# Neighbourhood attention of a four-layer network: values products turned onto column halves, the gate folded in per pair of heads, and the first gate projection moved ahead of the second queries and keys

## The chip, the cores and the metric

The kernel runs on one core of one Trainium2 chip. The metric is device microseconds of one execution, median of three. The engines are TensorE (PE, with its weight loads as PEld), VectorE (DVE), ScalarE (ACT), GpSimd (POOL) and SyncE (SP), which starts the weight transfers. Each takes its instructions in the order in which the program lists them, and they wait for each other by semaphores.

## What is computed

A block of two layers (windowed and sparse attention, causal attention, and two squared-ReLU MLPs) is followed by a second block of two layers, over 256 tokens of width 1024. The change lies in the first layer of the second block, whose mixer is a neighbourhood attention with 16 heads of 64 on a grid of 4 by 64 tokens. All four grid rows are within reach of each other, so a query sees all rows, and 16 columns by mask:

```python
proj = h @ w_in
q, k, v, gate = jnp.split(proj, 4, axis=-1)
...
sc = jnp.einsum('bhqd,bhqnd->bhqn', qb, kg).astype(jnp.float32) * scale
sc = sc + bb.astype(jnp.float32)[None]
pr = jax.nn.softmax(sc, axis=-1).astype(vg.dtype)
return jnp.einsum('bhqn,bhqnd->bhqd', pr, vg)
...
return (o * jax.nn.silu(gate)) @ w_out
```

## The kernel before

**Projections.** A product with a weight matrix runs by tiles of 4 x 128 rows by 512 columns (1 MB). ScalarE rounds a tile into a high part `w_hi` (L1344), VectorE subtracts it for the low part `w_lo` (L1919), and TensorE sums three products (L1729 high by high, L1732 with the low weights, L1735 with the low rows), first for tokens 0 to 127, then for tokens 128 to 255, each into a bank of PSUM. A projection of 512 columns is two such tiles: `q[1](0)` is the first half of the contraction of the second queries, `q[1](1)` the second, after which ScalarE evicts both banks into `tok` (L1484). A gate projection is evicted twice, plain (L1484) and through tanh (L1487), and VectorE completes the SiLU (L2212). All projections of this stage but the very first queries use banks 0 and 1. The high and low parts of a tile are made some tiles ahead: each projection step first makes those of the tile that lies `ahead_by` tiles later (two where nothing is given, one ahead of a row transpose).

**Attention.** Heads go in pairs, `p` = 0 to 7. `turn_pair(p)` transposes the queries and keys of a pair (L1708, bank 7; ScalarE copies them out, L1442). `scores(p)` is L1815 into banks 2 and 3; VectorE adds the bias (L2372) and takes the least of each row (L2376), head by head, and ScalarE takes the exponential with the sum of each row (L1545, four a pair). `probs(p)` transposes the probabilities (L1837, banks 4 and 5; ScalarE copies them to `probs_t`, L1578). `values(p)` multiplies them with the values (L1882, bank 6): the probabilities are the stationary operand, 64 columns of values stream, eight products a pair. VectorE divides by the sums (L2452 the reciprocal, L2455 the product) into `u`. When four pairs are done, `gated` multiplies half of `u` with the gate (L2462), and `split("o")` transposes that half (L1696, 16 transposes in all, by two) and splits it into high and low parts (L1389 and L1397 on ScalarE, L2102, L1926 and L1930 on VectorE) for the output projection `y`.

**The other layer of the block** has the mode "full", and already does its values as the change will do here: L2425 and L2427 divide the gate's rows by the sums, L1851 transposes them into bank 7, L1867 multiplies with the values stationary, and L2441 and L2444 multiply the two.

**Order.** One list, `plan`, is written out by hand. Each engine walks it and does its own part of every entry. So where an entry stands sets its place in five queues at once. Of this stage the order before is, with `v0` the first values projection:

```python
v0 = v[0](1)
scores(0, [turned[0]])
turn_pair(1, (q0, k0), bias_rows)
q[1](0)
scores(1, [turned[1]]), probs(0)
turn_pair(2, (q0, k0), bias_rows)
q1 = q[1](1)
```

Of the kernel before, what the change touches and what calls it, by code (L numbers as in the profile page):

```python
# [75 lines left out]
NORMED_BY_SCALAR = ("window",)  # L76
GATED_OUT = ("full",)
GATE_COL = {"full": 1536}

# [50 lines left out]
def make_plan(R):  # L130

    plan, tiles = [], []
    count = {"split": 0, "ada": 0, "sums": 0, "product": 0, "job": 0, "rows": 0, "cut": 0, "pair": 0, "index": 0, "gated": 0, "ssq": 0, "high": 0, "x": 0, "half": 0, "cast": 0}
    cuts = {}
# [15 lines left out]
    def add(kind, **k):  # L150
        plan.append({"kind": kind, **k})
        return plan[-1]
# [181 lines left out]
    def silu(it):  # L334

        add("silu", banks=it["banks"], end=it["end"])

    def gated(half, col):

        return add("gated", half=half, col=col + half * 512, n=tick("gated", T))  # L340

# [427 lines left out]

    def out_rows(i, steps, col):  # L770

# [3 lines left out]
        def split(half):  # L775
            if i:
                split_out(half, o_last[half])
                return
            rows_of_half = first_gated if i == 0 and half == 0 else gated(half, col)
            split_rows("o", KD, "ht", 0, halves=(half,), after=("gated", rows_of_half["n"]))  # L780

# [39 lines left out]
    scores(0, [turned[0]])  # L821
    turn_pair(1, (q0, k0), bias_rows)
    q[1](0)
    scores(1, [turned[1]]), probs(0)
    turn_pair(2, (q0, k0), bias_rows)
    q1 = q[1](1)
    scores(2, [turned[2]]), values(0, (v0,)), probs(1)
    turn_pair(3, (q0, k0), bias_rows)
    k[1](0)
    scores(3, [turned[3]]), values(1), probs(2)  # L830
    k1 = k[1](1)
    values(2), probs(3)
    v[1](0)
    values(3)
    turn_pair(4, (q1, k1), bias_rows)
    v1 = v[1](1)
    scores(4, [turned[4]])
    turn_pair(5, (q1, k1), bias_rows)
    g[0](0)
    scores(5, [turned[5]]), probs(4)  # L840
    turn_pair(6, (q1, k1), bias_rows)
    silu(g[0](1, 2))
    scores(6, [turned[6]]), values(4, (v1,)), probs(5)
    first_gated = gated(0, 3 * D)
    turn_pair(7, (q1, k1), bias_rows)
    g[1](0, 1)

    def after_near(y, split):
        scores(7, [turned[7]])
        values(5), probs(6)  # L850
        last_gates = g[1](1, 1)
        split(0)
        silu(last_gates)
        values(6), probs(7)
        y[0](0, 2)
        values(7)
        y[1](0, 1, ts=(0,))
        split(1)
        y[1](0, 2, ts=(1,))

    out_rows(0, after_near, 3 * D)

# [62 lines left out]

    out_rows(1, after_full, 1536)
    add("final", ssq=count["ssq"], rows=tick("rows", 2))
# [46 lines left out]

def block_kernel(nc, R, out, toeplitz, gate_parts):
    plan, order, split, sum_tiles, product_tiles = make_plan(R)
    p_after = [2 * (max(i["g"] for i in plan if i["kind"] == "probs" and i["mode"] == mode) + 1) for mode in ("near", "full")]

    with ExitStack() as ctx:
# [131 lines left out]
        normed = sem("normed")  # L1111
        gate_done = sem("gate_done")
        index_scores = sem("index_scores")
# [10 lines left out]
        ident = const("ident")  # L1124
        sources = {"x": x, "xhat": u, "o": u}

# [455 lines left out]
        def _(pe):  # L1582
# [13 lines left out]
            for it in plan:  # L1596
# [72 lines left out]
                elif kind == "turn_early" or kind == "turn_split" and not it.get("turned"):  # L1669
# [12 lines left out]
                    if it["src"] == "cq":  # L1682
                        enter(it["after"])
                    if it["src"] == "o" and it["after"][0] == "gated":
                        pe.wait_ge(gate_done, it["after"][1])
                    elif it["src"] == "o":
                        enter(it["after"])
                    if it["src"][0] == "p":
# [151 lines left out]
                elif kind == "values":  # L1840
                    mode = it["mode"]
                    blocks = turned_blocks(mode)
                    enter(it["after"])
                    enter(it["banks"])
                    b, _ = it["banks"][0]
                    if mode in GATED_OUT:
                        pe.wait_ge(gates_scaled, it["p"] + 1)
                        enter(it["gate"])
                        col = GATE_COL[mode] + P * it["p"]
                        for t in range(T):  # L1850
                            mm = nc.tensor.transpose(bank[it["gate"][0][0]][:, t * P:(t + 1) * P], tok[:, t, col:col + P], ident)  # L1851
                        mm.then_inc(gates_turned, 1)
                    if mode in NORMED_OUT:
                        pe.wait_ge(sums_turned, it["g"] + 1)
                        for t in range(T):
                            for j in range(2):
                                nc.tensor.matmul(bank[b][j * HD:(j + 1) * HD, S + t * P:S + (t + 1) * P],
                                                 rs[:, it["g"] % PAIRS_HELD, t, j:j + 1].broadcast_to([P, HD]), ident, start=True, stop=True)
                    if mode in TURNED_OUT + GATED_OUT + NORMED_OUT:
                        for s, used in it["turned"]:  # L1860
                            pe.wait_ge(bank_free[s], used)
                        for k in range(T):
                            t0 = next(t for t in range(T) if (k, t) in blocks)
                            i = blocks.index((k, t0))
                            for j in range(2):
                                v = it["heads"][j][3]
                                mm = nc.tensor.matmul(bank[b][j * HD:(j + 1) * HD, t0 * P:T * P], tok[:, k, v:v + HD],  # L1867
                                                      probs_t[:, j, i:i + T - t0, :].rearrange("p b s -> p (b s)"),
                                                      start=k == 0, stop=k == T - 1)
                                if k == T - 1:  # L1870
                                    mm.then_inc(head_out, 1)
                        continue
                    for j in range(2):
                        s, used = it["turned"][j]
                        pe.wait_ge(bank_free[s], used)
                        v = it["heads"][j][3]
                        for t in range(T):
                            o = t * P + j * HD
                            nk = head_cols(mode, t) // P
                            for k in range(nk):  # L1880
                                i = blocks.index((k, t))
                                mm = nc.tensor.matmul(bank[b][:, o:o + HD], probs_t[:, j, i, :], tok[:, k, v:v + HD],  # L1882
                                                      start=k == 0, stop=k == nk - 1)
                        mm.then_inc(head_out, 1)


        @block.vector
        def _(dve):
# [124 lines left out]
            for it in plan:  # L2013
# [406 lines left out]
                elif kind == "scale_gate":  # L2420
                    g, col = it["g"], GATE_COL[it["mode"]] + P * it["p"]
                    r = g % PAIRS_HELD
                    for b, used in it["scores"]:
                        dve.wait_ge(bank_free[b], used + 1)
                    link(nc.vector.reciprocal(rs[:, r, :, :], sums[:, r, :, :]))  # L2425
# [11 lines left out]
                elif kind == "values" and it["mode"] in GATED_OUT:  # L2437
                    b, used = it["banks"][0]
                    dve.wait_ge(gates_turned, it["p"] + 1)
                    gate, (turned_in, n) = tmp_b[:, 0:S], it["gate"][0]  # L2440
# [5 lines left out]

                elif kind == "values" and it["mode"] not in TURNED_OUT + NORMED_OUT:
                    mode, g = it["mode"], it["g"]
                    r = g % PAIRS_HELD
                    b, used = it["banks"][0]  # L2450
                    hh = it["heads"][0][4]
                    link(nc.vector.reciprocal(rs[:, r, :, :], sums[:, r, :, :]))  # L2452
                    dve.wait_ge(head_out, 2 * g + 2)
                    o = u[:, :, hh * HD:(hh + 2) * HD].rearrange("p t (h d) -> p t h d", h=2)
                    nc.vector.tensor_tensor(o, bank[b][:, 0:T * P].rearrange("p (t h d) -> p t h d", t=T, h=2),  # L2455
                                            rs[:, r, :, :].unsqueeze(3).broadcast_to([P, T, 2, HD]), ALU.mult).then_inc(bank_free[b], 1)
                    dve.wait_ge(bank_free[b], used + 1)

                elif kind == "gated":
                    for t in range(T):  # L2460
                        o = u[:, t, it["half"] * 512:(it["half"] + 1) * 512]
                        nc.vector.tensor_tensor(o, o, tok[:, t, it["col"]:it["col"] + 512], ALU.mult).then_inc(gate_done, 1)  # L2462

# [29 lines left out]
```

## Time and profile before

| | |
|---|---|
| median of 3 runs | 1016.22 us (1016.15 to 1017.5) |
| the profiled execution | 1016.17 us |
| its span, first to last instruction | 1014.3 us |
| mean granted TensorE clock | 0.985 |
| TensorE busy | 960.2 us, 95% of the span |
| VectorE, ScalarE busy | 705.2 us, 544.8 us |

The profiled execution is longer than its span by 1.9 us, which lie around the first and the last instruction. The stage that is changed runs from about 714 us (first scores) to about 822 us (the output projection).

### The profile page before, as it was taken

How to read it: one execution, taken by the hardware profiler on the slowest of the kernel's cores; microseconds unless marked ns; L12 is line 12 of the kernel's file. 1: busy time of each engine (PE TensorE's matmuls, PEld its weight loads, DVE VectorE, ACT ScalarE, POOL GpSimd, SP SyncE). 2: the span in 40 equal slices, each digit the busy share in tenths (PEclk: the TensorE clock that was granted, in tenths of full speed). 3: DMA queues.
4: the chain of work that ended last, by engine and by line, in shares of the span. 5: the costliest groups of instructions: out<-in, count | busy, mean ns of one | idle time of the engine just before them, and what ended most of it. 6: DMA issues, size and time to landing. Idle time of an engine off the chain costs nothing.

```text
span 1014.3 us, 14630 instructions
## 1 busy us (share of the span) xinstructions
PE 960.2 (95%) x5660; PEld 779.4 (77%) x5660; DVE 705.2 (70%) x1053; ACT 544.8 (54%) x873; POOL 58.8 (6%) x51
## 2 busy tenths in 40 slices
PE   6987997999999999999899999999999999998995
PEld 3663576998898877777798989877888887876784
DVE  3588658876878886667875544588546778797775
ACT  3367744644445354655564546436565666657672
POOL 0001001400000001000332100000000000000000
PEclk9999998999999999999999999999999999999998
DMA  9748676899998589422789965545433345551141
GB/s 350 274 142 312 204 249 194 281 332 315 325 316 319 186 298 299 161 88 84 259 261 268 281 202 194 183 162 190 143 123 127 115 166 194 179 166 63 32 167 41
DMA packets 108212, 209.09 MB, mean 206 GB/s; under 512 B 3728, under 2 KB 37920, under 8 KB 108144
## 3 DMA queue, kind: packets, MB, share of 16 engines
q1 hardware_dynamic: 103808, 193.26, 56.0%
q0 software_dynamic: 4336, 14.90, 5.9%
q8 instruction: 46, 0.75, 0.3%
q14 instruction: 22, 0.18, 0.1%
HBM read 206.96 MB, written 1.18 MB: 205 GB/s over the span
## 4 chain that ended last, share of the span: by engine, by line
PE 72%; DVE 12%; DMA 6%; ACT 6%; issue 3%; SPq 1%; ACTq 0%; DVEq 0%
PE bank L1729 15%; PE bank L1732 14%; PE bank L1735 14%; PE bank L1796 5%; PE bank L1790 4%; PE bank L1793 4%; DVE w_lo L1919 3%; DMA raw<-in_mlp_w 3%; PE bank L1815 2%; DMA raw<-in_ada_w 2%; ACT w_hi L1344 2%; PE bank L1639 2%; PE bank L1837 2%; PE bank L1867 1%; DMA tok<-in_ada_w 1%
## 5 line engine op out<-in xcount | busy, mean ns | idle before, releaser
L1919 DVE TENSOR_TENSOR w_lo<-raw,w_hi 128x2048 fp32r<-128x2048 f32 (+2 forms) x134 | 306.4, 2295 | 156.3 <-ACT w_hi L1344 155.5
L1344 ACT ACTIVATE w_hi<-raw 128x2048 fp32r<-128x2048 f32 (+2 forms) x134 | 248.6, 1858 | 133.3 <-DMA raw<-in_mlp_w 66.1
L1729 PE MATMUL bank<-w_hi,ht_hi 128*128 128x512 f32 (+1 forms) x528 | 146.3, 399 | 2.7 <-ACT full L1408 1.9
L1732 PE MATMUL bank<-w_lo,ht_hi 128*128 128x512 f32 (+1 forms) x544 | 145.8, 391 | 1.0 <-DVE w_lo L1919 0.9
L1735 PE MATMUL bank<-w_hi,ht_lo 128*128 128x512 f32 (+1 forms) x528 | 140.1, 388 | 0.0
L1732 PEld LDWEIGHTS bank<-w_lo,ht_hi 128*128 128x128 f32 x544 | 102.3, 190 | 23.5 <-DVE w_lo L1919 1.8
L1729 PEld LDWEIGHTS bank<-w_hi,ht_hi 128*128 128x128 f32 x528 | 95.1, 190 | 26.2 <-issue 7.7
L1735 PEld LDWEIGHTS bank<-w_hi,ht_lo 128*128 128x128 f32 x528 | 98.8, 189 | 20.6
L1732 PE MATMUL bank<-w_lo,hid_hi 128*128 128x512 f32 x256 | 68.5, 390 | 0.0
L1729 PE MATMUL bank<-w_hi,hid_hi 128*128 128x512 f32 x240 | 64.9, 392 | 0.0
L1735 PE MATMUL bank<-w_hi,hid_lo 128*128 128x512 f32 x240 | 64.2, 390 | 0.0
L1790 PE MATMUL bank<-ht_hi,w_hi 128*128 128x256 f32 x448 | 63.4, 285 | 0.3 <-ACT w_hi L1344 0.2
L1796 PE MATMUL bank<-ht_hi,w_lo 128*128 128x256 f32 x448 | 63.3, 284 | 0.3 <-DVE w_lo L1919 0.3
L1793 PE MATMUL bank<-ht_lo,w_hi 128*128 128x256 f32 x448 | 62.9, 283 | 0.0
L1790 PEld LDWEIGHTS bank<-ht_hi,w_hi 128*128 128x128 f32 x448 | 57.9, 192 | 2.6 <-issue 2.3
L1796 PEld LDWEIGHTS bank<-ht_hi,w_lo 128*128 128x128 f32 x448 | 57.7, 192 | 0.9 <-DVE w_lo L1919 0.9
L1793 PEld LDWEIGHTS bank<-ht_lo,w_hi 128*128 128x128 f32 x448 | 57.8, 192 | 0.0
L1732 PEld LDWEIGHTS bank<-w_lo,hid_hi 128*128 128x128 f32 x256 | 48.1, 188 | 10.1
L1735 PEld LDWEIGHTS bank<-w_hi,hid_lo 128*128 128x128 f32 x240 | 45.1, 188 | 9.4
L1729 PEld LDWEIGHTS bank<-w_hi,hid_hi 128*128 128x128 f32 x240 | 44.4, 188 | 9.5 <-issue 0.8
L1408 ACT ACTIVATE full<-bank,aff 128x128 f32<-128x128 f32 x48 | 18.0, 455 | 54.5 <-PE bank L1745 54.5
L1930 DVE TENSOR_TENSOR hid_lo<-full,hid_hi 128x512 fp32r<-128x512 f32 x32 | 26.3, 828 | 29.5 <-ACT hid_hi L1468 29.4
(252 smaller groups left out, 1260.4 us busy)
## 6 DMA issues: line engine op xcount, KB each, us to landing
raw<-in_mlp_w SPq DMA_DIRECT2D x64, 1024.0 KB, 6.3
raw<-in_ada_w SPq DMA_DIRECT2D x44, 1024.0 KB, 6.7
raw<-in_a_w_in SPq DMA_DIRECT2D x16, 1024.0 KB, 5.3
raw<-in_c_w_in SPq DMA_DIRECT2D x12, 1024.0 KB, 6.3
raw<-in_b_w_in SPq DMA_DIRECT2D x10, 1024.0 KB, 5.1
raw<-in_ple_w_gate SPq DMA_DIRECT2D x8, 1024.0 KB, 5.0
raw<-in_ab_w_in SPq DMA_DIRECT2D x4, 1024.0 KB, 9.8
tok<-in_ada_w SPq DMA_DIRECT2D x4, 1024.0 KB, 12.8
```

The lines of the kernel that those rows point to most:

```text
L1344: nc.scalar.activation(split_parts(n)[0], raw_tile(t), ACT.Copy).then_inc(high_done, 1)
L1639: mm = nc.tensor.matmul(bank[b][g:g + 32, :], c, w[:, i, half * 512:(half + 1) * 512], start=it["k"] == 0, stop=it["k"] == KD - 2)
L1729: nc.tensor.matmul(dst, a_hi[:, first + k, rows], hi[:, k, :], start=it["first"] and k == 0, stop=False)
L1732: nc.tensor.matmul(dst, a_hi[:, first + k, rows], lo[:, k, :], start=False, stop=False)
L1735: mm = nc.tensor.matmul(dst, a_lo[:, first + k, rows], hi[:, k, :], start=False, stop=it["last"] and k == it["kc"] - 1)
L1790: nc.tensor.matmul(dst, hi[:, k, cols], ht_hi[:, k, :], start=k == 0, stop=False)
L1793: nc.tensor.matmul(dst, hi[:, k, cols], ht_lo[:, k, :], start=False, stop=False)
L1796: mm = nc.tensor.matmul(dst, lo[:, k, cols], ht_hi[:, k, :], start=False, stop=k == KD - 1)
L1815: done.append(nc.tensor.matmul(bank[b][:, t * S:t * S + m], qkt[part, qc, t * P:(t + 1) * P], qkt[part, kc, 0:m], start=True, stop=not masks))
L1837: mm = nc.tensor.transpose(bank[b][:, i * P:(i + 1) * P], probs[:, g % 2, j, t, k * P:(k + 1) * P], ident)
L1919: nc.vector.tensor_tensor(lo, raw_tile(split[n]), hi.bitcast(F32), ALU.subtract).then_inc(low_done, 1)
L1930: nc.vector.tensor_tensor(lo, v, hi.bitcast(F32), ALU.subtract).then_inc(split_done, 1)
```

## The change

Four things are done. The mode "near" joins the modes whose values products have the values stationary (64 columns for a weight load, 256 columns of probabilities streaming, so that the two heads of a pair fill the two halves of the array's columns and the result comes out transposed). The gate's rows are divided by the sums, transposed and multiplied with that result, pair by pair, and the multiplication by halves and the transposes of the output go. The first gate projection `g[0]` moves from behind `v[1]` to ahead of `q[1]`. And the tail is written in another order: the last gate half comes before `probs(4)`, and the first output projection is split by tokens. The wait of the gate's scaling is on the exponentials.

```diff
-GATED_OUT = ("full",)
-GATE_COL = {"full": 1536}
+GATED_OUT = ("near", "full")
+GATE_COL = {"near": 3 * D, "full": 1536}
...
     scores(0, [turned[0]])
     turn_pair(1, (q0, k0), bias_rows)
+    g[0](0)
+    scores(1, [turned[1]])
+    silu(g[0](1))
+    turn_pair(2, (q0, k0), bias_rows)
+    probs(0)
     q[1](0)
-    scores(1, [turned[1]]), probs(0)
-    turn_pair(2, (q0, k0), bias_rows)
-    q1 = q[1](1)
     scores(2, [turned[2]]), values(0, (v0,)), probs(1)
     turn_pair(3, (q0, k0), bias_rows)
+    q1 = q[1](1)
+    scores(3, [turned[3]]), values(1), probs(2)
     k[1](0)
-    scores(3, [turned[3]]), values(1), probs(2)
+    values(2), probs(3)
     k1 = k[1](1)
-    values(2), probs(3)
+    o_last = {0: values(3)}
     v[1](0)
-    values(3)
     turn_pair(4, (q1, k1), bias_rows)
     v1 = v[1](1)
     scores(4, [turned[4]])
     turn_pair(5, (q1, k1), bias_rows)
-    g[0](0)
-    scores(5, [turned[5]]), probs(4)
+    g[1](0)
     turn_pair(6, (q1, k1), bias_rows)
-    silu(g[0](1, 2))
-    scores(6, [turned[6]]), values(4, (v1,)), probs(5)
-    first_gated = gated(0, 3 * D)
+    scores(5, [turned[5]])
+    last_gates = g[1](1, 1)
+    silu(last_gates)
     turn_pair(7, (q1, k1), bias_rows)
-    g[1](0, 1)
+    probs(4)
 
     def after_near(y, split):
-        scores(7, [turned[7]])
-        values(5), probs(6)
-        last_gates = g[1](1, 1)
         split(0)
-        silu(last_gates)
+        scores(6, [turned[6]]), values(4, (v1,)), probs(5)
+        y[0](0, 1, ts=(0,))
+        scores(7, [turned[7]]), values(5), probs(6)
+        y[0](0, 1, ts=(1,))
         values(6), probs(7)
-        y[0](0, 2)
-        values(7)
         y[1](0, 1, ts=(0,))
+        o_last[1] = values(7)
         split(1)
         y[1](0, 2, ts=(1,))
...
-                    for b, used in it["scores"]:
-                        dve.wait_ge(bank_free[b], used + 1)
+                    if it["mode"] == "near":
+                        dve.wait_ge(probs_ready, 2 * it["p"] + 2)
+                    else:
+                        for b, used in it["scores"]:
+                            dve.wait_ge(bank_free[b], used + 1)
```

`split` now stands for `split_out`: ScalarE makes one high part straight from the transposed output (L1554), VectorE one (L1926) and both low parts (L1930). What this does to the queues is shown at three places, with the changed kernel's line numbers (11 lower on TensorE, 25 lower on VectorE, from the lines above). A name such as bank0 is a bank of PSUM.

First place, TensorE, behind `scores(1)`. The end of `g[0](1)` (tokens 0 to 127 in bank0, 128 to 255 in bank1), `turn_pair(2)`, `probs(0)`, and the start of `q[1](0)`, after the change:

```order
L1724 MATMUL bank0<-w_hi,ht_lo 128x512 x4
L1718 MATMUL bank1<-w_hi,ht_hi 128x512 x4
L1721 MATMUL bank1<-w_lo_50,ht_hi 128x512 x4
L1724 MATMUL bank1<-w_hi,ht_lo 128x512 x4
L1697 MATMUL bank7<-consts,tok 128x128 x4
L1826 MATMUL bank4<-consts,probs 128x128 x4
L1826 MATMUL bank5<-consts,probs 128x128 x4
L1718 MATMUL bank0<-w_hi,ht_hi 128x512 x4
```

Between the gate projection and the next one, which begins in the same banks, stand a pair's transposes and one set of probabilities. Before, the projection `q[1](1)` ended here (its last rows are the first one below, bank numbers left out), and `scores(2)`, `values(0)`, `probs(1)` and `turn_pair(3)` stood ahead of the next, `k[1](0)`:

```order
L1735 MATMUL bank<-w_hi,ht_lo 128x512 x4
L1815 MATMUL bank<-qkt 128x256 x4
L1882 MATMUL bank<-tok,probs_t 128x64 x8
L1837 MATMUL bank<-consts,probs 128x128 x8
L1708 MATMUL bank<-consts,tok 128x128 x4
L1729 MATMUL bank<-w_hi,ht_hi 128x512 x4
```

Three of these four steps have moved to other places, and the banks' next user follows sooner.

Second place, TensorE, `scores(2)` to the start of `q[1](1)` after the change. The values' one row has become two, the gate's transposes into bank 7 and the products, and bank 7 is also where the next pair's queries and keys are transposed:

```order
L1804 MATMUL bank2<-qkt 128x256
L1804 MATMUL bank3<-qkt 128x256
L1840 MATMUL bank7<-consts,tok 128x128 x2
L1855 MATMUL bank6<-probs_t,tok 64x256 x4
L1826 MATMUL bank4<-consts,probs 128x128 x4
L1826 MATMUL bank5<-consts,probs 128x128 x4
L1697 MATMUL bank7<-consts,tok 128x128 x4
L1718 MATMUL bank0<-w_hi,ht_hi 128x512 x4
```

Bank 7 thus has to be emptied by VectorE between the two.

Third place, VectorE, in the tail after the change, from the end of `scores(6)` to the scaling for pair 6:

```order
L2419 COPY tmp_b<-bank7 128x256
L2422 TENSOR_TENSOR u<-bank6,tmp_b 128x256
L2403 RECIPROCAL rs<-sums 128x4
L2405 TENSOR_TENSOR tok<-tok,rs 128x2x128
L1894 TENSOR_TENSOR w_lo_50<-raw,w_hi 128x2048
L2347 SCALAR_TENSOR_TENSOR biased<-bank2,near_bias 128x256 x2
L2351 TENSOR_REDUCE nmx<-biased 128x2
L2347 SCALAR_TENSOR_TENSOR biased<-bank3,near_bias 128x256 x2
L2351 TENSOR_REDUCE nmx<-biased 128x2
L2419 COPY tmp_b<-bank7 128x256
L2422 TENSOR_TENSOR u<-bank6,tmp_b 128x256
L2403 RECIPROCAL rs<-sums 128x4
```

The low part of the tile for `y[1](0)` (the row `w_lo_50`) now stands between the scaling for pair 5 and the scores of pair 7. Before, no low part stood between the scores of pair 6 and those of pair 7:

```order
L2452 RECIPROCAL rs<-sums 128x4
L2455 TENSOR_TENSOR u<-bank6,rs 128x2x128
L2462 TENSOR_TENSOR u<-u,tok 128x512 x2
L2372 SCALAR_TENSOR_TENSOR biased<-bank2,near_bias 128x256 x2
L2376 TENSOR_REDUCE nmx<-biased 128x2
L2372 SCALAR_TENSOR_TENSOR biased<-bank3,near_bias 128x256 x2
```

## Rows read from the trace of the kernel before

**Rows 1.** The page: busy time, share of the span, instructions.
```profile
PE 960.2 (95%) x5660; PEld 779.4 (77%) x5660; DVE 705.2 (70%) x1053; ACT 544.8 (54%) x873; POOL 58.8 (6%) x51
```

**Rows 2.** Stretch by stretch: us, busy of each engine, then PEclk, DMA share, GB/s.
```profile
714.00:789.00 75.00, 74.93 (x428) 61.54 (x428) 42.42 (x64) 44.87 (x93) 0.00 (x0) 1.00 0.39 127
790.00:822.00 32.00, 32.00 (x186) 27.58 (x187) 22.77 (x32) 18.02 (x29) 1.33 (x2) 1.00 0.37 124
```

**Rows 3.** TensorE in order of time: start, us, what, idle before.
```profile
720.98 1.13 PE L1815 MATMUL bank<-qkt 64*128 64x256 f32 x8
722.04 1.09 PE L1837 MATMUL bank<-consts,probs 128*128 128x128 f32 x8
...
723.33 1.18 PE L1729 MATMUL bank<-w_hi,ht_hi 128*128 128x512 f32 x4
...
730.08 2.00 PE L1882 MATMUL bank<-tok,probs_t 128*128 128x64 f32 x16
731.92 1.04 PE L1837 MATMUL bank<-consts,probs 128*128 128x128 f32 x8
...
789.98 1.14 PE L1815 MATMUL bank<-qkt 64*128 64x256 f32 x8 [1.05 <-ACT qkt L1442]
...
799.25 1.04 PE L1696 MATMUL bank<-consts,u 128*128 128x128 f32 x8
800.12 1.90 PE L1882 MATMUL bank<-tok,probs_t 128*128 128x64 f32 x16
```

**Rows 4.** TensorE in the "full" layer, the same columns.
```profile
919.58 0.44 PE L1851 MATMUL bank<-consts,tok 128*128 128x128 f32 x2
919.95 1.09 PE L1867 MATMUL bank<-probs_t,tok 128*64 128x256 f32 x8
920.97 1.09 PE L1837 MATMUL bank<-consts,probs 128*128 128x128 f32 x8
...
928.36 0.41 PE L1851 MATMUL bank<-consts,tok 128*128 128x128 f32 x2 [2.04 <-ACT qkt L1442]
...
929.71 1.85 PE L1837 MATMUL bank<-consts,probs 128*128 128x128 f32 x8
```

**Rows 5.** ScalarE in order of time.
```profile
727.42 1.06 ACT L1578 ACTIVATE probs_t<-bank 128x512 f32<-128x512 f32 x2
...
778.90 1.91 ACT L1344 ACTIVATE w_hi<-raw 128x2048 fp32r<-128x2048 f32 x1
...
782.41 0.72 ACT L1487 ACTIVATE full<-bank,rms 128x512 f32<-128x512 f32 x1
...
795.04 1.06 ACT L1578 ACTIVATE probs_t<-bank 128x512 f32<-128x512 f32 x2
```

**Rows 6.** VectorE in order of time.
```profile
780.84 2.29 DVE L1919 TENSOR_TENSOR w_lo<-raw,w_hi 128x2048 fp32r<-128x2048 f32 x1 [4.41 <-ACT w_hi L1344]
783.05 1.41 DVE L2212 SCALAR_TENSOR_TENSOR tok<-full,tok 128x512 f32<-128x512 f32 x2
784.49 0.75 DVE L2372 SCALAR_TENSOR_TENSOR biased<-bank,near_bias 128x256 f32<-128x256 f32 x2
...
787.27 0.17 DVE L2452 RECIPROCAL rs<-sums 128x4 f32<-128x4 f32 x1
...
791.15 0.76 DVE L2372 SCALAR_TENSOR_TENSOR biased<-bank,near_bias 128x256 f32<-128x256 f32 x2 [1.93 <-PE bank L1815]
```

**Rows 7.** By line: duration ns min/median/max, first and last start.
```profile
L2427 DVE TENSOR_TENSOR tok<-tok,rs x8: 424/424/427, 916.7 to 957.5; 128x256 f32<-128x256 f32 x8
L2441 DVE COPY tmp_b<-bank x8: 415/418/419, 922.2 to 960.3; 128x256 f32<-128x256 f32 x8
```

**Rows 8.** TensorE behind other idle stretches, and one stretch's granted clock.
```profile
493.29 1.06 PE L1745 MATMUL bank<-consts,u 128*128 128x128 f32 x8 [1.08 <-DVE u L2219]
676.67 1.51 PE L1729 MATMUL bank<-w_hi,ht_hi 128*128 128x512 f32 x4 [1.86 <-ACT full L1408]
930.00:931.00 1.00, 1.00 (x7) 1.00 (x6) 0.93 (x4) 1.00 (x5) 0.00 (x0) 0.50 0.00 0
```

More of the change, by code:

```diff
@@ L132, in make_plan @@
     plan, tiles = [], []
-    count = {"split": 0, "ada": 0, "sums": 0, "product": 0, "job": 0, "rows": 0, "cut": 0, "pair": 0, "index": 0, "gated": 0, "ssq": 0, "high": 0, "x": 0, "half": 0, "cast": 0}
+    count = {"split": 0, "ada": 0, "sums": 0, "product": 0, "job": 0, "rows": 0, "cut": 0, "pair": 0, "index": 0, "ssq": 0, "high": 0, "x": 0, "half": 0, "cast": 0}
     cuts = {}
@@ L336, in silu @@
         add("silu", banks=it["banks"], end=it["end"])
-    def gated(half, col):
-        return add("gated", half=half, col=col + half * 512, n=tick("gated", T))
     ada_end, ada_bank = {}, {}
@@ L768, in make_plan, with out_rows @@
     mlp(1, None)
-    def out_rows(i, steps, col):
+    def out_rows(i, steps):
         w = R[("a" if i == 0 else "b") + "_w_out_2"][0]
@@ L775, in split @@
         def split(half):
[L776 to L780, printed above, removed]
+            split_out(half, o_last[half])
         steps(y, split)
@@ L838, in make_plan @@
     turn_pair(5, (q1, k1), bias_rows)
-    g[0](0)
-    scores(5, [turned[5]]), probs(4)
+    g[1](0)
     turn_pair(6, (q1, k1), bias_rows)
-    silu(g[0](1, 2))
-    scores(6, [turned[6]]), values(4, (v1,)), probs(5)
-    first_gated = gated(0, 3 * D)
+    scores(5, [turned[5]])
+    last_gates = g[1](1, 1)
+    silu(last_gates)
     turn_pair(7, (q1, k1), bias_rows)
-    g[1](0, 1)
+    probs(4)
     def after_near(y, split):
-        scores(7, [turned[7]])
-        values(5), probs(6)
-        last_gates = g[1](1, 1)
         split(0)
-        silu(last_gates)
+        scores(6, [turned[6]]), values(4, (v1,)), probs(5)
+        y[0](0, 1, ts=(0,))
+        scores(7, [turned[7]]), values(5), probs(6)
+        y[0](0, 1, ts=(1,))
         values(6), probs(7)
-        y[0](0, 2)
-        values(7)
         y[1](0, 1, ts=(0,))
+        o_last[1] = values(7)
         split(1)
         y[1](0, 2, ts=(1,))
-    out_rows(0, after_near, 3 * D)
+    out_rows(0, after_near)
     w = R["b_w_in_2"][0]
@@ L924, in after_full @@
         y[1](0, 2, ts=(1,))
-    out_rows(1, after_full, 1536)
+    out_rows(1, after_full)
     add("final", ssq=count["ssq"], rows=tick("rows", 2))
@@ L976, in block_kernel @@
     plan, order, split, sum_tiles, product_tiles = make_plan(R)
+    first_gated = min(i["g"] for i in plan if i["kind"] == "scale_gate")
     p_after = [2 * (max(i["g"] for i in plan if i["kind"] == "probs" and i["mode"] == mode) + 1) for mode in ("near", "full")]
@@ L1111, in block_kernel @@
         normed = sem("normed")
-        gate_done = sem("gate_done")
         index_scores = sem("index_scores")
@@ L1124, in block_kernel @@
         ident = const("ident")
-        sources = {"x": x, "xhat": u, "o": u}
+        sources = {"x": x, "xhat": u}
         def raw_tile(t):
@@ L1683, in _ @@
                         enter(it["after"])
[L1684 to L1687, printed above, removed]
                     if it["src"][0] == "p":
@@ L1846, in _ @@
                     if mode in GATED_OUT:
-                        pe.wait_ge(gates_scaled, it["p"] + 1)
+                        pe.wait_ge(gates_scaled, it["g"] - first_gated + 1)
                         enter(it["gate"])
@@ L1858, in _ @@
                                                  rs[:, it["g"] % PAIRS_HELD, t, j:j + 1].broadcast_to([P, HD]), ident, start=True, stop=True)
[L1859 to L1872, printed above, removed]
@@ L1873, in _ @@
-                    for j in range(2):
-                        s, used = it["turned"][j]
-                        pe.wait_ge(bank_free[s], used)
[L1876 to L1884, printed above, removed]
+                    for s, used in it["turned"]:
+                        pe.wait_ge(bank_free[s], used)
@@ new lines, in _ @@
+                    for k in range(T):
+                        t0 = next(t for t in range(T) if (k, t) in blocks)
+                        i = blocks.index((k, t0))
+                        for j in range(2):
+                            v = it["heads"][j][3]
+                            mm = nc.tensor.matmul(bank[b][j * HD:(j + 1) * HD, t0 * P:T * P], tok[:, k, v:v + HD],
+                                                  probs_t[:, j, i:i + T - t0, :].rearrange("p b s -> p (b s)"),
+                                                  start=k == 0, stop=k == T - 1)
+                            if k == T - 1:
+                                mm.then_inc(head_out, 1)
@@ L2438, in _ @@
                     b, used = it["banks"][0]
-                    dve.wait_ge(gates_turned, it["p"] + 1)
+                    dve.wait_ge(gates_turned, it["g"] - first_gated + 1)
                     gate, (turned_in, n) = tmp_b[:, 0:S], it["gate"][0]
@@ L2445, in _ @@
                     dve.wait_ge(bank_free[b], used + 1)
[L2447 to L2462, printed above, removed]
 _INS = ["x", "ab_w_in", "ab_w_uq", "ab_w_uiq", "ab_sinks", "ab_w_out", "c_w_in", "c_w_out",
```

## Prediction

> **What bounds the kernel now.** The page comes first: TensorE is busy 95% of the span, VectorE 70%, ScalarE 54% [rows 1]. That is an average over many stages, so the stretches of this stage come next: from 714 to 789 us TensorE is busy 74.93 of 75 us, from 790 to 822 us all of it, both at full granted clock, while the transfers take less than 0.4 of their engines' time [rows 2]. Between the two lies its only wait of the stage, 1.05 us for the turned queries and keys of pair 7 [rows 3]. So here the time is what TensorE has to do, and work taken from it is gained one for one, as long as the others keep ahead. They have slack on average only (VectorE 42 of 75 us, ScalarE 45), and as each engine keeps its order, one late piece can stop TensorE. The reader should therefore sum TensorE's work first, and then walk the three queues side by side. The profiled execution took 1016.17 us, practically the median of the runs (1016.22), so the sum is made against 1016.2.
>
> **What TensorE saves.** The values products of a pair stand from 730.08 to the probabilities' transposes at 731.92, 1.84 us [rows 3]. The "full" layer shows the new form: gate transposes 919.58 to 919.95, products to 920.97, together 1.39 us [rows 4]. Eight pairs save 0.45 each, 3.6 us. The output's transposes (799.25 to 800.12, 0.87 us, and once more for the other half) go: 1.7 us. The 1.05 us wait goes too, since `turn_pair(7)` has moved ahead of `probs(4)` and `scores(6)`. Against it stands about 0.2 us for the first output projection in two pieces with other work between. Sum: 6.15 us less.
>
> A rule of the Trainium skill speaks against this part. The row gives 115 ns per product of 64 columns (1.84 us for 16) and 127 ns per product of 256 (1.02 for 8) [rows 3, 4]. "TensorE: Matmul & The Clock Gate", section "Back-to-back issue gap", gives the isolated spacing as columns over 2.4 GHz plus 2.5 ns, so 29 and 109 ns. By it a pair's products would go from 0.47 to 0.87 us, and the values part would cost 3.3 us and not save; with the gate's transposes more. The same section says that the formula counts too little at few columns, where weight loads set the pace, and this trace agrees: I take the rows.
>
> **What is hidden.** VectorE gets a copy (0.42) and a division of the gate (0.42) per pair [rows 7] and loses the two gatings by halves; ScalarE loses two evictions and two copies. In the average this is nothing. The weight tiles keep their sequence of sizes and slots, and the transfers run tiles ahead, so no transfer is late. What counts is where TensorE meets a piece that isn't ready. I find four places.
>
> *Place 1, banks 0 and 1 behind `g[0](1)`.* Up to `scores(1)` nothing changes, and its exponentials end where ScalarE's copy begins now, 727.42 [rows 5]. Behind them ScalarE now has the high part of a tile and four evictions of the gate half: 778.90 to the end of the last at 783.13 shows 4.23 us for just these [rows 5]. So banks 0 and 1 are free at 731.65. TensorE begins `g[0](1)` at 722.04, takes about 5.6 us (723.33 to 730.08 less 1.06 of scores [rows 3]), then the pair's transposes and the probabilities (1.29, 722.04 to 723.33), and is at `q[1](0)` at 728.9. Wait: 2.8 us. Before, four steps covered such an eviction, about 4.1 us.
>
> *Place 2, bank 7.* Scores of pair 2 begin at S. VectorE starts on them at S + 1.17 (789.98 to 791.15 [rows 3, 6]), takes 2.78 us (784.49 to 787.27), and only then copies the gate out of bank 7 (0.42): S + 4.4. TensorE is there at S + 1.06 + 1.39 + 0.88 = S + 3.3. Wait: 1.05 us. For later pairs a projection lies between.
>
> *Place 3, the last gate.* With `g[1](1)` ending at E, ScalarE is just through with the exponentials of pair 5 and evicts until about E + 1.8; VectorE's second SiLU half (0.7) and the gate's division (0.62) end at E + 3.15. TensorE has 0.37 + 0.88 + 1.06 = 2.3 us of work. Wait, with the copy of the turned probabilities behind it: 0.95 us.
>
> *Place 4, the weight tile ahead of `scores(7)`.* Let D be the moment at which VectorE turns to the scores of pair 6 (after the split of the output's first half). The exponentials end at D + 3.89 (791.15 to 795.04 [rows 5, 6]), the copies for pair 5 at D + 4.9. Then comes the high part of the tile of `y[1](0)` (1.8, to D + 6.75), VectorE's low part (2.21, 780.84 to 783.05, to D + 9.0), the scores of pair 7 (2.78, D + 11.8), copy and product of pair 5 (0.9), reciprocal and division for pair 6 (0.62): D + 13.3. TensorE starts `y[0](0)` for the first tokens at D + 0.5, and with scores, values, probabilities and the second tokens (2.9, 1.06, 1.5, 0.88, 2.85) it stands at `values(6)` at D + 9.7. Wait: 3.6 us, and 0.3 more for the probabilities' copies: 3.9.
>
> The waits sum to 2.8 + 1.05 + 0.95 + 3.9 = 8.7 us, and TensorE's saving of 6.15 leaves 2.55 us **more** than before.
>
> **The clock.** This trace prices a wait above its length. Behind 2.04 us of idleness the eight transposes took 1.85 us instead of 1.09, and the granted clock of that microsecond is 0.50, the 1.2 GHz level [rows 4, 8]; behind 1.86 us four products took 1.51 us against 1.18 for such a set [rows 3, 8], and until the clock was back some 1.7 us were lost in either place (I estimate it so: about 3.4 us at half rate). Behind 1.05 and 1.08 us nothing slowed [rows 3, 8]. Places 1 and 4 lie above 1.86, places 2 and 3 below 1.08. So I add two falls of 1.7 us, 3.4. Bounds: nothing (no fall) to 1.7 each. I take 1.7, since idle stretches nearest in length showed it.
>
> Sum: 1016.2 + 2.55 + 3.4 = 1022.1 us. Behind the stage TensorE goes on as before, only later; the profile shows no slack against a fixed time there.
>
> **Rivals.**
>
> *The waits come but the clock holds at one place or both.* 1018.7 to 1020.5 us. For it: a fall needs the right moment, and none of the shown ones stands in this stage. Against: both waits are longer than the two shown. 0.24.
>
> *Faster.* ScalarE's high part of a weight tile (1.8 us) lies in the chains of places 1 and 4. If it were done by the time at which the chain comes to it, place 1 would be 1.0 us, and place 4 1.7 us in one piece and 0.3 in another, both below the 1.86 us behind which the clock fell: 1022.1 - 1.8 - 1.9 - 3.4 = 1015.0. It decides once both waits are shorter than that. For it: ScalarE is idle half of the stage. Against: the order puts the high part behind the exponentials in both places, and it cannot pass them. 0.09 with all milder forms of it that still gain.
>
> *No difference.* The change saves what the waits cost: 6.15 us against waits of that sum without a fall, or one wait of 4 us less than I count. 1014.5 to 1018.2, mostly outside the 0.2% (2 us) that a measurement of this kernel tells from no change. 0.06.
>
> *Slower still.* The first output projection's high parts or the scaling of pair 7 come late too (place 4 once more, behind `probs(7)`, where a tile's high and low part stand ahead of the gate's copy): 1.8 + 2.2 us against the 2.9 us of a half projection and some slack that I count on: up to 3 us more, 1025. 0.06.
>
> **How the numbers follow.** The forecast (both long waits, both falls, within a microsecond and a half) has 0.55. The range 1018.0 to 1024.3 takes in the rival with the clock and leaves out the fast cases and the slowest, under 0.2. Faster than 1014.2: 0.08. Within 0.2%: 0.07. Slower: 0.85.
>
> **What would show it.** In the changed kernel's trace: values products of 1.0 us with gate transposes of 0.37 ahead, and none of the output's transposes. TensorE idle 2.8 us ahead of `q[1](0)`, released by a ScalarE eviction of the gate (the tanh); 1.0 us ahead of `turn_pair(3)`, released by VectorE's copy of the gate; 0.9 us ahead of `values(4)`; 3.6 us ahead of the gate transposes of pair 6, released by VectorE's division. A granted clock of 0.5 for about 3.4 us behind the first and the fourth. What follows the stage begins 5.9 us later than before. Wrong I would be made by an eviction that starts before the exponentials end, by a low part that isn't in VectorE's way at place 4, or by a clock that holds.

## The result, and the profile after

The changed kernel takes 1023.3 us, the median of 5 runs (1019.7 to 1025.0); the kernel before took 1017.3 us on the same chip. The ratio is 1.0060, with a 95% interval of 1.0042 to 1.0077: slower by 6.0 us, where 5.9 were forecast. The profiled execution took 1024.43 us, its span is 1022.6 us.

The page: busy time, share of the span, instructions, as in [rows 1] before.

```profile
PE 959.0 (94%) x5596; PEld 771.4 (75%) x5596; DVE 708.1 (69%) x1061; ACT 544.3 (53%) x869; POOL 58.7 (6%) x51
```

TensorE has 64 matmul instructions fewer and is busy 1.2 us less, and yet the span is 8.3 us longer. (The trace has two instructions for each values product: 16 for the eight of a pair before, 8 for the four of a pair now. So the 115 and 127 ns of the prediction are per instruction. The gate's 16 transposes stand in for the output's 16.) A mean over the whole tells nothing here: the stage has to be cut out. It runs from the first scores to the transposes of `p_rows`, which follow the output projections. In the kernel before it begins at 713.85:

```profile
713.85 1.14 PE L1815 MATMUL bank<-qkt 64*128 64x256 f32 x8
...
821.87 0.60 PE L1696 MATMUL bank<-consts,p_rows 128*128 128x128 f32 x4
```

These are the first and the last row of 108.02 us. In the changed kernel it runs from 715.56 to 830.36, 114.80 us (rows below). It is 6.8 us longer; it also starts 1.7 us later, which is not put down to the change, since in a second trace of the same kernel it starts at 713.27, earlier than before. TensorE of the changed kernel in order of time: start, us, what, idle before.

```profile
715.56 1.13 PE L1804 MATMUL bank<-qkt 64*128 64x256 f32 x8
...
729.76 1.04 PE L1826 MATMUL bank<-consts,probs 128*128 128x128 f32 x8
733.43 2.04 PE L1718 MATMUL bank<-w_hi,ht_hi 128*128 128x512 f32 x4 [2.63 <-issue]
735.27 1.75 PE L1721 MATMUL bank<-w_lo,ht_hi 128*128 128x512 f32 x4
...
737.78 1.09 PE L1718 MATMUL bank<-w_hi,ht_hi 128*128 128x512 f32 x4
...
741.68 0.44 PE L1840 MATMUL bank<-consts,tok 128*128 128x128 f32 x2
742.05 1.08 PE L1855 MATMUL bank<-probs_t,tok 128*64 128x256 f32 x8
743.07 1.09 PE L1826 MATMUL bank<-consts,probs 128*128 128x128 f32 x8
745.03 0.66 PE L1697 MATMUL bank<-consts,tok 128*128 128x128 f32 x4 [0.87 <-DVE tmp_b L2419]
...
798.28 0.41 PE L1840 MATMUL bank<-consts,tok 128*128 128x128 f32 x2 [0.92 <-DVE tok L2405]
...
804.49 0.44 PE L1840 MATMUL bank<-consts,tok 128*128 128x128 f32 x2
...
808.64 1.07 PE L1724 MATMUL bank<-w_hi,ht_lo 128*128 128x512 f32 x4
813.02 0.66 PE L1840 MATMUL bank<-consts,tok 128*128 128x128 f32 x2 [3.31 <-DVE tok L2405]
813.69 1.98 PE L1855 MATMUL bank<-probs_t,tok 128*64 128x256 f32 x8
815.60 1.97 PE L1826 MATMUL bank<-consts,probs 128*128 128x128 f32 x8
817.22 1.80 PE L1718 MATMUL bank<-w_hi,ht_hi 128*128 128x512 f32 x4
...
819.79 1.09 PE L1724 MATMUL bank<-w_hi,ht_lo 128*128 128x512 f32 x4
...
830.36 0.60 PE L1685 MATMUL bank<-consts,p_rows 128*128 128x128 f32 x4
```

All four waits are there, in their places: 2.63, 0.87, 0.92 and 3.31 us, 7.73 together, and no other shows as idle time. The first is put down to "issue", which names no engine; who holds it is read on ScalarE, in the same kernel:

```profile
728.64 0.49 ACT L1538 ACTIVATE probs<-biased,nmx 128x256 f32<-128x256 f32 x1
729.04 0.19 ACT L1538 ACTIVATION_READ_ACCUMULATOR probs<-biased,nmx 128x1 f32 x1
729.13 1.90 ACT L1337 ACTIVATE w_hi<-raw 128x2048 fp32r<-128x2048 f32 x1
730.93 0.66 ACT L1477 ACTIVATE tok<-bank,rms 128x512 f32<-128x512 f32 x1
...
732.64 0.68 ACT L1480 ACTIVATE full<-bank,rms 128x512 f32<-128x512 f32 x1
```

The last exponential, the high part of a tile, four evictions: these end at 733.3, and TensorE starts at 733.43. For the fourth wait VectorE tells it, in the same kernel:

```profile
803.50 0.42 DVE L2405 TENSOR_TENSOR tok<-tok,rs 128x256 f32<-128x256 f32 x1
806.39 2.29 DVE L1894 TENSOR_TENSOR w_lo<-raw,w_hi 128x2048 fp32r<-128x2048 f32 x1 [2.46 <-ACT w_hi L1337]
808.60 0.75 DVE L2347 SCALAR_TENSOR_TENSOR biased<-bank,near_bias 128x256 f32<-128x256 f32 x2
...
812.50 0.43 DVE L2405 TENSOR_TENSOR tok<-tok,rs 128x256 f32<-128x256 f32 x1
```

VectorE stands 2.46 us for ScalarE's high part, then makes the low part, and only then turns to the scores of pair 7, which TensorE had long delivered; the gate of pair 6 comes last, at 812.50, and TensorE goes on at 813.02. The granted clock, stretch by stretch (columns as in [rows 2]):

```profile
734.00:735.00 1.00, 1.00 (x4) 0.81 (x3) 0.93 (x3) 1.00 (x3) 0.00 (x0) 0.50 0.11 41
...
814.00:815.00 1.00, 1.00 (x7) 0.54 (x4) 0.14 (x1) 0.00 (x0) 0.00 (x0) 0.50 0.06 16
...
817.00:818.00 1.00, 1.00 (x5) 0.91 (x4) 0.00 (x0) 0.74 (x2) 0.00 (x0) 0.50 0.00 0
```

Behind both long waits the clock is at the 1.2 GHz level. Behind the second it is there for longer than the 3.4 us that were forecast: it is at 0.50 from 812 us, before TensorE goes on at 813.02, until 818, and at 0.70 in the microsecond after that. What a fall costs can be read from starts. Behind the first wait 733.43 to 737.78 is 4.35 us, where a second trace took 2.81 (below), so 1.5 us. Behind the second 813.02 to 819.79 is 6.77 us, where the same six rows took 4.15 a pair earlier (804.49 to 808.64), so 2.6 us more. Of these, 0.3 us are not the clock's: the products start 0.67 us behind the gate's transposes (813.02 to 813.69) and not 0.37, and in e2, where the granted clock is still 1.00 at that place, the distance is the same 0.67 us, with 0.26 of it shown as idle behind the copies of the turned probabilities (the row at 810.25 below). So the clock took 2.3 us here.

### The profile page after: what moved, and what is told of

It is laid out like the page before. It is cut to its first block, busy times and chain, and to the rows that moved or that the text cites. A ratio compares the mean times of both kernels' runs of the same rounds, so it can differ in the third digit from the quotient of the medians.

```text
span 1022.6 us, 14519 instructions
## 1 busy us (share of the span) xinstructions
PE 959.0 (94%) x5596; PEld 771.4 (75%) x5596; DVE 708.1 (69%) x1061; ACT 544.3 (53%) x869; POOL 58.7 (6%) x51
## 4 chain that ended last, share of the span: by engine, by line
PE 66%; DVE 13%; DMA 8%; ACT 7%; issue 5%; SPq 1%; ACTq 0%; DVEq 0%
PE bank L1718 14%; PE bank L1721 13%; PE bank L1724 13%; DMA raw<-in_mlp_w 4%; PE bank L1785 4%; PE bank L1779 4%; PE bank L1782 4%; PE bank L1804 3%; DVE w_lo L1894 3%; DMA raw<-in_ada_w 3%; ACT w_hi L1337 2%; PE bank L1855 2%; PE bank L1826 2%; PE bank L1632 2%; DMA raw<-in_ab_w_in 2%
```

## Experiments

Times are medians, ratios are to the kernel before on the same chip. The interval of the changed kernel reaches 1.8 us to either side, so a difference of two medians is not good to tenths. As the start of the stage varies between executions, each trace was also measured by the length of the stage, from first scores to `p_rows`:

| kernel | median us (runs) | ratio, 95% interval | stage us | TensorE idle in it |
|---|---|---|---|---|
| before | 1016.58 to 1017.49 (3 sets) | 1 | 108.02 | 1.05 |
| changed | 1023.32 (5) | 1.0060, 1.0042 to 1.0077 | 114.80 | 7.73 |
| changed, second trace | 1020.64 (1) | | 113.60 | 7.74 |
| e2, late high part | 1019.59 (12) | 1.0024, 1.0013 to 1.0034 | 111.42 | 6.96 |
| e2, second trace | 1020.58 (1) | | 111.54 | 7.01 |
| e3, tile ahead moved | 1019.73 (12) | 1.0025, 1.0013 to 1.0038 | 109.78 | 5.23 |
| e4, both | 1015.99 (12) | 0.9986, 0.9975 to 0.9997 | 107.14 | 4.21 |
| e5, old values form | 1033.56 (5) | 1.0151, 1.0125 to 1.0176 | 122.56 | 10.08 |
| e1, other banks | 1019.42 (12) | 1.0031, 1.0016 to 1.0046 | 110.74 | 6.42 |
| e6, four edits | 1013.39 (12) | 0.9976, 0.9959 to 0.9992 | 104.22 | 1.93 |

**e2: ScalarE's high part out of the way at place 1.**

```diff
-    silu(g[0](1))
+    silu(g[0](1, 1))
```

> The changed kernel, with one number changed: the step of the first gate half makes the high and low part one tile ahead and not two, so ScalarE's 1.8 us for a weight tile no longer stand between the exponentials of pair 1 and the eviction of the gate. Theory A (the price of a TensorE wait is its length, plus a clock fall where it is long): the wait ahead of the second queries falls from 2.63 to 0.8 us, the granted clock stays at 1.00 behind it, and the kernel gains 1.8 + 1.5 = 3.3 us, to about 1020. Theory B (the clock falls whatever the length, or for another cause): the wait falls but the two slow groups stay, gain 1.8 us, about 1021.5. Theory C (this wait isn't worth its length, because a later wait grows by as much): no gain, 1023.

Measured: 3.7 us less than the changed kernel, where 3.3 were expected. Ahead of the second queries TensorE waits 0.82 us, and nothing slows behind it (rows of e2's TensorE):

```profile
730.78 1.17 PE L1718 MATMUL bank<-w_hi,ht_hi 128*128 128x512 f32 x4 [0.82 <-issue]
...
810.25 1.10 PE L1855 MATMUL bank<-probs_t,tok 128*64 128x256 f32 x8 [0.26 <-ACT probs_t L1571]
811.28 1.97 PE L1826 MATMUL bank<-consts,probs 128*128 128x128 f32 x8
```

So the high part was 1.8 us of that wait. Some 0.8 us comes back at place 2, whose wait grows from 0.87 to 1.66 us, because two low parts now stand in a row on VectorE ahead of the scores of pair 2. The expectation had left this out, and that the sum came near all the same is luck: behind the unchanged wait at place 4 the clock took 1.6 us in this trace (809.58 to 815.61, less 4.15 and the 0.3 for the copies) and not 2.3. By the parts the edit is worth some 2.5 us: 1.8 of wait and 1.5 of clock, less 0.8.

**e3: the weight tile out of the tail.**

```diff
-        y[0](0, 1, ts=(0,))
+        y[0](0, 0, ts=(0,))
```

> The changed kernel, with one number changed: the first piece of the output projection makes no weight tile ahead, so no high part and no low part stands between the scores of pair 6 and those of pair 7. Theory A: the wait of 3.31 us ahead of the gate transposes of pair 6 goes, and the clock fall behind it (2.6 us) with it: gain 5.9 us, to about 1017.4, the time of the kernel before. If the wait is due to something else in VectorE's or ScalarE's queue (the split of the output, the gate's copy), 2 us or more of it stay: 1019.5 to 1022.

Measured: 3.6 us less, not 5.9. The stage is 5.0 us shorter than in the first trace of the changed kernel and 3.8 than in the second. The 3.31 us are gone with the slow clock behind them, but the low part that was pushed back is late itself, which the expectation left out:

```profile
811.57 1.20 PE L1721 MATMUL bank<-w_lo,ht_hi 128*128 128x512 f32 x4 [0.82 <-DVE w_lo L1894]
```

**e4: both edits together.**

> Both edits in one: no weight tile ahead in the tail, one tile ahead at the first gate half. Theory A: the gains add, 3.3 + 5.9 = 9.2 us less than the changed kernel, about 1014.1, which is 0.3% faster than the kernel before: TensorE's saving of some 6 us then comes through less the waits that stay (0.8, 0.9, 0.9). Rival: the values form and the gate's transposes save nothing by themselves, so with the waits gone the kernel is at best where it was, 1017 or more.

Measured: 7.3 us less than the changed kernel, where 9.2 were expected, and 0.14% below the kernel before (0.03 to 0.25%), within the 0.2% that the prediction calls no change. The two waits that e2 and e3 brought to light are both here, 1.66 us at place 2, where 0.9 were counted, and 0.81 for the low part; they are 1.6 of the 1.9 us that did not come. The preparation of weight tiles at two places thus made up the whole of the loss.

**e5: the old form of the values in the new order.**

In part, against the changed kernel:

```diff
-GATED_OUT = ("near", "full")
-GATE_COL = {"near": 3 * D, "full": 1536}
+GATED_OUT = ("full",)
+GATE_COL = {"full": 1536}
...
+    first_gated = gated(0, 3 * D)
```

> The new order with the old form: the values products with the probabilities stationary, the output gated by halves and transposed, as in the kernel before, but all entries where the change puts them. It splits the change in its two parts. Theory A: the order alone costs the waits (ahead of the second queries 2.6 and its clock fall, and at the tail some 3 to 4 and its clock fall), and the form's 5.3 us of TensorE work are missing, less the wait for bank 7 that isn't there: about 1027, 1% over the kernel before. Rival (the new form costs TensorE time, as the columns that it streams would say, 3.3 us): 1020 or below, faster than the changed kernel.

Measured: 10.2 us more than the changed kernel, where 4 were expected. The sign refutes the rival by which the new form costs TensorE time. The size is beyond the work alone: the stage is 7.8 us longer, of which 2.35 are waits. The clock falls at three places and not at two (1.5, 1.7 and 1.6 us by starts, against 3.9 in the changed kernel), which is another 0.9; some 4.5 us are left for the form's work. (The medians lie 2.5 us further apart than the stages; e5's five runs spread over 7 us, and its profiled one took 1031.42.) With the old form the transposes of the output need a whole gated half, and in the new order each half comes just too late, by 2.54 and 2.01 us (TensorE of e5):

```profile
798.49 1.07 PE L1698 MATMUL bank<-consts,u 128*128 128x128 f32 x8 [2.54 <-DVE u L2464]
...
815.72 1.97 PE L1884 MATMUL bank<-tok,probs_t 128*128 128x64 f32 x16 [2.91 <-ACT probs_t L1580]
...
826.69 1.07 PE L1698 MATMUL bank<-consts,u 128*128 128x128 f32 x8 [2.01 <-DVE u L2464]
827.51 1.63 PE L1731 MATMUL bank<-w_hi,ht_hi 128*128 128x512 f32 x4
```

The order and the form belong together: in this order the form is worth 7.8 us of stage, with the waits and the fall that it brings or spares, and not only the 5.1 us that its TensorE work comes to by the rows of the two kernels (3.4 for the values, 1.7 for the transposes).

**e1: other banks for the first gate half.**

```diff
-    g = [opened(w, 3 * D + j * 512, ..., j), (0, 1)) for j in range(2)]
+    g = [opened(w, 3 * D + j * 512, ..., j), ((4, 5), (0, 1))[j]) for j in range(2)]
...
-    probs(0)
     q[1](0)
+    probs(0)
```

> The whole computation, the changed kernel with only the first gate half in the banks of the probabilities (4 and 5), so that the second queries need not wait for its eviction, and the probabilities' transposes of pair 0 behind the first half of the second queries. Theory: the wait of 2.63 us ahead of the second queries goes and the slow clock behind it (1.5 us in the trace of the changed kernel) with it, 4.1 us less than the changed kernel, 1019.2 us; the gate copy ahead of the transposes of pair 3 is then late by more than before (up to 1.7 us instead of 0.87, since VectorE no longer gets a lead while TensorE stands), which makes it 1020. Rival (banks 0 and 1 are not what is waited for, but ScalarE as a whole): the wait moves behind and the time stays within 1 us of the changed kernel's.

Measured: 1019.42 us, 3.9 less (in another set of runs, whose kernel before stood at 1016.58). There is no wait ahead of the second queries, so banks 0 and 1 were what TensorE stood for. A part of it comes back as a new wait of 1.46 us, for the gate of pair 0, whose division belongs to `probs(0)`, moved with it, and now stands behind a low part on VectorE; the one for bank 7 shrinks to 0.46. First TensorE, then VectorE of e1:

```profile
735.53 0.41 PE L1840 MATMUL bank<-consts,tok 128*128 128x128 f32 x2 [1.46 <-DVE tok L2405]
...
738.43 0.66 PE L1697 MATMUL bank<-consts,tok 128*128 128x128 f32 x4 [0.46 <-DVE tmp_b L2419]
```

```profile
732.44 2.29 DVE L1894 TENSOR_TENSOR w_lo<-raw,w_hi 128x2048 fp32r<-128x2048 f32 x1 [1.04 <-ACT w_hi L1337]
...
734.85 0.42 DVE L2405 TENSOR_TENSOR tok<-tok,rs 128x256 f32<-128x256 f32 x1
```

**Two second traces: does the clock's fall hang on the program?**

> The changed kernel once more, unchanged, for a second trace. If the clock's fall follows from the length of the wait, the two waits (2.6 us ahead of the second queries, 3.3 us ahead of the gate transposes of pair 6) are again followed by the 1.2 GHz level, for about 1.5 and 2.6 us of loss. If it needs a moment of its own besides, one of the falls is missing or of another length, and the span moves by as much.

> The kernel of the late high part once more, unchanged, for a second trace: in its first trace 3.32 us of idleness ahead of the gate transposes of pair 6 stood without a slow clock behind them, where the changed kernel's 3.31 us had one. If that hangs on the program, the same is seen here; if it hangs on the execution, this trace may show the fall, and a span that is longer by the 2 to 3 us that it costs.

The second trace of the changed kernel has the same four waits to a hundredth, but the fall behind the first is missing:

```profile
731.14 1.16 PE L1718 MATMUL bank<-w_hi,ht_hi 128*128 128x512 f32 x4 [2.63 <-issue]
...
733.95 1.07 PE L1718 MATMUL bank<-w_hi,ht_hi 128*128 128x512 f32 x4
...
809.15 0.66 PE L1840 MATMUL bank<-consts,tok 128*128 128x128 f32 x2 [3.31 <-DVE tok L2405]
809.83 1.98 PE L1855 MATMUL bank<-probs_t,tok 128*64 128x256 f32 x8
```

The two traces differ ahead of the stage too, behind the wait whose row in the kernel before is [rows 8]; first and second trace:

```profile
678.39 1.81 PE L1718 MATMUL bank<-w_hi,ht_hi 128*128 128x512 f32 x4 [1.87 <-ACT full L1401]
```

```profile
677.20 1.16 PE L1718 MATMUL bank<-w_hi,ht_hi 128*128 128x512 f32 x4 [1.86 <-ACT full L1401]
```

The expectation for e2's second trace rests on a misreading of mine: I had looked at the first row behind the 3.32 us alone (1.10 us, above) and not at the next, which took 1.97 in place of 1.09. The fall is in both of e2's traces, a product group late. Over all traces the fall came behind 3.31 to 3.33 us in 5 of 5, behind 2.62 to 2.63 us in 3 of 4, behind the 2.04 to 2.05 us of the "full" layer in 5 of 10, and behind the 1.86 to 1.87 us ahead of this stage in 5 of 10. Of e5's three other waits it came behind 2.91 and 2.01 us and not behind 2.54. Behind 1.46 to 1.66 us it came in none of four. Behind the 2.04 us of the "full" layer, in the kernel of e6 and in the first trace of the changed kernel:

```profile
925.45 0.41 PE L1841 MATMUL bank<-consts,tok 128*128 128x128 f32 x2 [2.04 <-ACT qkt L1436]
...
926.81 1.09 PE L1827 MATMUL bank<-consts,probs 128*128 128x128 f32 x8
```

```profile
936.65 0.41 PE L1840 MATMUL bank<-consts,tok 128*128 128x128 f32 x2 [2.05 <-ACT qkt L1435]
...
938.00 1.94 PE L1826 MATMUL bank<-consts,probs 128*128 128x128 f32 x8
```

A fall need not cost what it takes. In the first trace of the changed kernel, with the fall, the second set of scores behind this wait starts 7.91 us after it (936.65 to 944.56), and in the second trace, without, 7.65 us after it (933.13 to 940.78): without the fall TensorE meets a next wait of 1.03 us, and with it that wait is gone.

**e6: the version that beats both.** It takes e1's banks and e3's tail, moves `turn_pair(3)` ahead of `scores(2)`, and lets ScalarE make the tail's high part before the exponentials of pair 7.

```diff
-    probs(0)
     q[1](0)
+    probs(0)
+    turn_pair(3, (q0, k0), bias_rows)
     scores(2, [turned[2]]), values(0, (v0,)), probs(1)
-    turn_pair(3, (q0, k0), bias_rows)
...
-        y[0](0, 1, ts=(0,))
+        y[0](0, 0, ts=(0,))
+        add("next_high", until=count["split"])
         scores(7, [turned[7]]), values(5), probs(6)
```

> The whole computation, the changed kernel with four edits: its first gate half goes into the banks of the probabilities (4 and 5) and not into those of the projections, with the probabilities' transposes of pair 0 behind the first half of the second queries; the transposes of pair 3 stand ahead of the scores of pair 2; the first output projection for tokens 0 to 127 prepares no weight tile; and ScalarE makes the high part for the second output projection ahead of the exponentials of pair 7. Theory (the two values of the kernel with two late pieces mended, 1015.99 us, less the waits that its trace still shows and that these edits take away: 0.82 us ahead of the second queries, 1.66 us ahead of the transposes of pair 3, 0.81 us in front of the products with the low weights of the second output projection): 3.3 us less, 1012.7 us, some 4.7 us below the kernel before. The wait of 0.92 us for the last gate stays. Rival: the time is given back elsewhere (the transposes of pair 0 in a row with those of pair 3 and the evictions of ScalarE meet, or the waits were covering one behind them), and it stays at 1015 to 1016 us.

Measured: 1013.39 us, 3.2 us below the 1016.58 of the kernel before in the same set (0.24%, with an interval of 0.08 to 0.41%), whose stage is 3.8 us longer. Against the changed kernel the stage is 10.6 and 9.4 us shorter (first and second trace). 1012.7 was expected, "some 4.7 us below the kernel before", which in this set stood 0.9 us lower. One wait was not foreseen, though e1 shows it too: two are left, 1.01 us for the gate of pair 0 and 0.92 us for the last gate. The tail's low part starts right behind the scaling of pair 6's gate, since its high part is made ahead of pair 7's exponentials. ScalarE and VectorE of e6:

```profile
799.50 1.90 ACT L1338 ACTIVATE w_hi<-raw 128x2048 fp32r<-128x2048 f32 x1
801.30 0.50 ACT L1539 ACTIVATE probs<-biased,nmx 128x256 f32<-128x256 f32 x1
```

```profile
803.51 0.42 DVE L2406 TENSOR_TENSOR tok<-tok,rs 128x256 f32<-128x256 f32 x1
803.86 2.28 DVE L1895 TENSOR_TENSOR w_lo<-raw,w_hi 128x2048 fp32r<-128x2048 f32 x1
```

## Why the sum was right, and which terms were off

- **The four waits.** Places 1 to 4 were put at 2.8, 1.05, 0.95 and 3.6 us and stand at 2.63, 0.87, 0.92 and 3.31. The idle time in a row is not all that a wait costs: from start to start, less what the rows ahead take without a wait, the four cost 2.8, 1.1, 1.0 and 3.5 us, 8.4 in all. With the 0.3 us for the probabilities' copies it is 8.7, as in the sum. (Place 1 comes to 2.7 by its own terms, 731.65 less 728.93; 2.8 was written.) e1, e2 and e3 each took away the named cause, and the wait went or shrank with it.
- **TensorE's saving.** The form is as read from the "full" layer: 0.37 for the gate and 1.02 for the products (741.68, 742.05, 743.07). By the stage, 8.66 us of waits and 3.86 of clock less the 6.78 by which it grew leave 5.74 saved, the old wait included, where 6.15 stood in the sum. Pairs not behind scores had less to give (1.73 to 1.33 us, so 0.40); the rest is spread over pieces that I did not follow. By the isolated spacing in the Trainium skill's "TensorE: Matmul & The Clock Gate", section "Back-to-back issue gap", the form would have cost time. The same section says that this spacing counts too little at few columns; the rows bear that out (115 ns where it gives 29), and e5 too.
- **The clock: the term that was mis-sized.** I had put two falls of 1.7 us, one behind each long wait. They were 1.5 and 2.3 in the first trace, none and 2.7 in the second (809.15 to 816.32 is 7.17, less 4.15 and the 0.3 for the copies). Behind the same 3.3 us of e1 and e2, in three traces, it was 1.6: there the clock fell only after TensorE had gone on, and was down for some 3.4 us, as forecast; in the two traces of the changed kernel it was down while TensorE still stood, and stayed down for 5.6 and 6.4 us behind the wait. Why it stays down for longer there is open. The sum, 3.4, was thus met in part by luck, by falls of another size, one of which is not there in each execution. The rival in which the clock holds at one place (1018.7 to 1020.5 us) is what the second trace shows, at 1020.64 us; it and the forecast are two executions of one kernel rather than two kernels, and the runs from 1019.7 to 1025.0 span both.
- **The sum.** 2.55 of waits less savings came out as 2.9 (8.66 less 5.74), and 3.4 of clock as 3.9 in the first trace: 6.8 against 5.95; in the second the stage grew by 5.6. That the medians lie 6.0 apart, with 5.9 forecast, is closer than these terms deserve. Behind the stage nothing was given back, as forecast: from `p_rows` to the end of the span it is 192.4 us before and 192.2 after.
- **The rivals.** "Faster" needed the high part out of the chains at places 1 and 4; e4 makes that so by two edits (the one in the tail moves the low part too), and takes 1015.99 us where this rival had 1015.0. "No difference" failed on the same waits; its range, 1014.5 to 1018.2, lies inside 0.2% and not mostly outside it, as the prediction has it. "Slower still" did not come: the scaling of pair 7 was in time.

## What to carry to other kernels

Where one engine is busy all the time, a cut in its work is worth its length only as far as no other queue hands it a late piece: walk the queues side by side for each moved step, and count the weight-tile preparation that a step issues for a later one, since it holds up everything queued behind it. Two such high parts, each 1.9 us long on an engine idle nearly half of the time, and behind the second one a low part of 2.2 us, turned a saving of 5.7 us into a loss of 6.0. Price a wait of 1.9 us and more above its length, by an expected loss and not by a certain one, and look more than one row behind it before you call the clock unhurt.

## What the runs showed of the hardware

The fall of TensorE's clock behind an idle stretch does not follow from the program: one kernel, with the same waits to a hundredth of a microsecond, showed it behind 2.63 us in one execution and not in the other, and the same 2.04 us wait was followed by it in five of ten traces, as was one of 1.86 us. At the places of this stage it took 1.5 to 2.7 us: it began as late as a group of eight products behind the wait, and it took most where the granted clock stayed low for more than 5 us behind the wait's end (place 4 in both traces of the changed kernel). In the "full" layer, where another wait follows, it moved what came behind by 0.3 us only. I had expected one cost for one length. It may be a part of why the runs of one kernel spread over 5 us here; that wasn't tried.
